# Moving the low halves of six output weights from VectorE to GpSimd, with a new order of the first output units

## The edit

GpSimd makes the six low parts WOL, at the end of its program, in place of VectorE. ScalarE makes the high parts one, two and three at a time in steps 0, 1 and 2, where it made two in each. TensorE's first three units run ahead of the attention work of their step: heads 0 and 1 in step 0, head 2 in step 1, head 3 in step 2, heads 4 to 6 in step 3. Before, heads 1, 2, 3 and 4 ran behind the attention work of steps 0, 1 and 2. The wait on `y1_lo`, one for each head in unit 0, becomes one wait for the count 7 ahead of head 0 of the first three units.

```diff
@@ gpsimd, behind the last turn_parts @@
+        for k in range(6):
+            pool.wait_ge(S("oo_hi"), k + 1)
+            pool.tensor_tensor(WOL[:, k, :], WOR[:, k, :], WOH[:, k, :].bitcast(f32), ALU.subtract) \
+                .then_inc(S("oo_lo"), 1)
@@ tensor, out_odd @@
                     if u < 3:
                         pe.wait_ge(S(f"c_read{u}"), W_OO - OE_TILES)
+                        pe.wait_ge(S("y1_lo"), 7)
...
                 if k == 7:
                     pe.wait_ge(S("last_lo"), b + 1)
-                elif u == 0:
-                    pe.wait_ge(S("y1_lo"), k + 1)
@@ tensor @@
-        UNITS_AHEAD = ((0,), (), (), (5, 6))
-        UNITS_BEHIND = ((1,), (2,), (3, 4), ())
-
-        def first_units(heads):
-
-            for k in heads:
-                for u in range(3):
-                    out_odd(u, [k])
+        FIRST_UNITS = ((0, 1), (2,), (3,), (4, 5, 6))
@@ tensor, turn_steps @@
                 elif not project and i < 4:
-                    first_units(UNITS_AHEAD[i])
+                    for k in FIRST_UNITS[i]:
+                        for u in range(3):
+                            out_odd(u, [k])
...
-                if not project and i < 4:
-                    first_units(UNITS_BEHIND[i])
@@ scalar, turn_steps @@
                 if not project:
-                    for k in (2 * i + 2, 2 * i + 3) if i < 3 else ():
+                    for k in ((2,), (3, 4), (5, 6, 7))[i] if i < 3 else ():
                         weights_high(k)
@@ vector, turn_steps @@
-                for k in (2 * i + 2, 2 * i + 3) if not project and i < 3 else ():
-                    weights_low(k)
...
-        def weights_low(k):
-
-            dve.wait_ge(S("oo_hi"), k - 1)
-            tt(WOL[:, k - 2, :], WOR[:, k - 2, :], WOH[:, k - 2, :].bitcast(f32), ALU.subtract) \
-                .then_inc(S("oo_lo"), 1)
```

## The computation

```python
def odd_layer(x, g_pre, g_post, w_in, b_f, w_out, gq, gk, past_k, past_v, past_logf):
    h = rmsnorm(x, g_pre)
    proj = jnp.einsum('bld,de->ble', h, w_in)
    q, k, v, z, f_logit = jnp.split(proj, ODD_SPLITS, axis=-1)
    yc, k_rows, v_rows, logf_rows = fox_branch(q, k, v, z, f_logit + b_f.astype(f_logit.dtype),
                                               past_k, past_v, past_logf, gq, gk)
    o = jnp.einsum('ble,ed->bld', yc, w_out)
    return x + rmsnorm(o, g_post), k_rows, v_rows, logf_rows
```

## Baseline

| what | before |
|---|---|
| median of 3 runs | 1658.61 us (1658.11 to 1661.35) |
| time of the profiled execution | 1658.61 us |
| its span in the profile | 1656.8 us |
| PE busy | 1584.2 us, 96% |
| PEld busy | 1447.8 us, 87% |
| DVE busy | 794.4 us, 48% |
| ACT busy | 672.8 us, 41% |
| POOL busy | 438.0 us, 26% |
| mean granted clock of TensorE | 0.992 of full speed |

### Profiler output for the unedited kernel

One profiled execution on the slowest core, in us unless ns is written; L12 is line 12 of the kernel. 1 busy time (PEld: TensorE's weight loads), 2 busy tenths in 40 slices (PEclk: granted clock), 3 DMA queues, 4 the chain that ended last, 5 costly groups with the idle time before them and its releaser, 6 DMA issues. The chain is left out here.

```text
span 1656.8 us, 26538 instructions
## 1 busy us (share of the span) xinstructions
PE 1584.2 (96%) x9610; PEld 1447.8 (87%) x9610; DVE 794.4 (48%) x1701; ACT 672.8 (41%) x1249; POOL 438.0 (26%) x252
## 2 busy tenths in 40 slices
PE   5899999997999999999999999999999999999998
PEld 4899999997999999977877899889898988897775
DVE  5755677765785233193131463434344434434433
ACT  6432333322332332363344555444444445444322
POOL 1113445433221112155555231212121121212000
PEclk9999999999999999999999999999999999999999
DMA  5121121311102111125553546442241424123211
GB/s 147 40 67 58 56 69 58 99 44 54 53 25 55 39 39 48 53 98 174 186 178 118 70 74 65 42 61 58 42 75 41 70 35 68 41 67 134 102 67 42
DMA packets 128644, 120.55 MB, mean 73 GB/s; under 512 B 9714, under 2 KB 112532, under 8 KB 128588
## 3 DMA queue, kind: packets, MB, share of 16 engines
q1 hardware_dynamic: 127388, 115.46, 29.1%
q10 hardware_dynamic: 1200, 4.33, 0.7%
HBM read 101.10 MB, written 18.66 MB: 72 GB/s over the span
## 5 line engine op out<-in xcount | busy, mean ns | idle before, releaser
L679 PE MATMUL PB<-HH,WH 128*128 128x352 f32 x1872 | 621.6, 332 | 15.0 <-ACT XR L1183 6.0
L679 PE MATMUL PB<-HH,WL 128*128 128x352 f32 x1872 | 605.2, 323 | 0.0
L679 PE MATMUL PB<-HL,WH 128*128 128x352 f32 x1872 | 604.3, 323 | 0.0
L584 POOL TENSOR_TENSOR WL<-WRAW,WH 128x1024 fp32r<-128x1024 f32 x128 | 314.2, 2455 | 682.1 <-ACT WH L1163 682.0
L679 PEld LDWEIGHTS PB<-HH,WH 128*128 128x128 f32 x1872 | 354.8, 190 | 29.4 <-issue 18.9
L679 PEld LDWEIGHTS PB<-HL,WH 128*128 128x128 f32 x1872 | 355.8, 190 | 0.0
L679 PEld LDWEIGHTS PB<-HH,WL 128*128 128x128 f32 x1872 | 354.6, 189 | 0.0
L1163 ACT ACTIVATE WH<-WRAW 128x1024 fp32r<-128x1024 f32 x128 | 135.0, 1055 | 104.4 <-PE PB L679 70.2
L1599 ACT ACTIVATE SB<-SB,small 128x128 f32<-128x128 f32 (+8 forms) x72 | 53.9, 748 | 78.8 <-DVE small L1626 78.8
L679 PE MATMUL PB<-PT,VTOK 128*128 128x128 f32 (+2 forms) x624 | 81.5, 274 | 0.0
L679 PEld LDWEIGHTS PB<-PT,VTOK 128*128 128x128 f32 (+1 forms) x624 | 78.4, 191 | 1.5
(11 more groups left out here) (259 smaller groups left out, 2358.9 us busy)
## 6 DMA issues: line engine op xcount, KB each, us to landing
WRAW<-in_w_out_even_dram SPq DMA_DIRECT2D x48, 512.0 KB, 3.5
WRAW<-in_w_in_even_dram SPq DMA_DIRECT2D x44, 512.0 KB, 3.8
WRAW<-in_w_in_odd_dram SPq DMA_DIRECT2D x32, 512.0 KB, 8.3
ACSB<-acs_rows SPq DMA_DIRECT2D x16, 528.0 KB, 4.9
NFB<-nf_rows SPq DMA_DIRECT2D x8, 656.0 KB, 3.9
XS<-in_x_prompt_dram SPq DMA_DIRECT2D x8, 512.0 KB, 5.7
X<-in_x_prompt_dram SPq DMA_DIRECT2D x8, 512.0 KB, 5.0
x_rows<-X ACTq DMA_DIRECT2D x8, 512.0 KB, 5.2
```

The lines of the kernel that those rows point to most:

```text
L584: pool.tensor_tensor(WL[:, slot(w), :, :], WRAW[:, slot(w), :, :], WH[:, slot(w), :, :].bitcast(f32), ALU.subtract).then_inc(S("w_low"), 1)
L679: return pe.matmul(out, lhsT, rhs, start=start, stop=stop)
```

## On the chip

Change in run time: +1.4%.

| what | before | after |
|---|---|---|
| median of four executions | 1658.61 us | 1682.92 us (1682.24 to 1685.58) |
| span of the profiled execution | 1656.8 us | 1681.0 us |
| PE busy | 1584.2 us | 1593.9 us |
| POOL busy | 438.0 us | 452.5 us |
| mean granted clock of TensorE | 0.992 | 0.985 |

The changed kernel is slower: the ratio is 1.014, with a 95% interval of 1.0127 to 1.0154. The span is 24.2 us longer. TensorE carries out the same 9,610 matmuls, yet its busy time grew by 9.7 us. That is a first sign that waits are not all of the loss.

What follows compares the result with a forecast made beforehand. TensorE was taken to set the end of the last turn's start: a 6.0 us later start plus 14 us of waits, less the 4 before, makes 16 us of lasting loss. Forecast 1674.5 us, range 1668 to 1681.

Steps and rivals of the forecast that it cites:

- The start of head 0: Start of the last turn: TensorE's head 0 waits for head 6's low part, ending at 1526.63 us, and starts 6.0 us later.
- The ring: Last turn, steps 1 to 3: low weights ahead of attention work make engines wait in turn; TensorE idles 4.8, 5.6, 3.6 us.
- The sum of the waits: Last turn: TensorE's waits sum to 14 us where about 4 stood; with the 6.0 us later start, 16 us.
- The range: Whole kernel: 1668 to 1681 us around 1674.5; slower 0.94, within 0.2% 0.03, faster 0.03.
- GpSimd in place of VectorE: Low parts in the last turn's ring: GpSimd's subtraction takes 2.46 us where VectorE's ended in time to cost 0.77.
- freeing VectorE: Last turn: VectorE, freed of six subtractions, was not what held this stretch back; no size given.
- The other side: Last turn: early low part of head 6 and high copies let heads 0, 1 fill 2.65 us wait: 1656.5; faster 0.03.

## Looking back

### Why the prediction named the waits and missed the clock

The main cause of the slower time is the new order of the first output units. TensorE asks for a low weight part ahead of the attention work of the same step, while the high part that it is made from stands behind that attention work on ScalarE. So TensorE, VectorE, ScalarE and the engine of the low part wait for each other in a ring, once a step. The stretch in which this happens runs from the norm matmul just ahead of head 0's output matmuls to the turn of the 32 sample rows in step 3 of the last turn, 25.5 us in the kernel before. With the new order alone, low parts still on VectorE, it took 12.9 us longer, 7.4 by waits and 5.5 by matmuls that ran slower behind them; the whole change cost 23.5 us there, 14.6 and 8.9, and 24.3 us of time (1658.61 to 1682.92 us).

- **The start of head 0.** The prediction said that TensorE would wait 6.0 us for the low part of head 6, and that the 2.65 us wait a little later would then be past. Right: it waited 5.86 us, head 0 started 0.1 us after that low part ended, and the later wait was gone. With this wait alone in the old kernel the stretch grew by 4.6 us, 3.2 of them by waiting; the forecast's 6.0 less the 2.65 is 3.35.
- **The ring.** The prediction put the waits of steps 1, 2 and 3 at 4.8, 5.6 and 3.6 us, 14 together. They were 4.79, 4.91 and 3.05, 12.75 together. The mechanism was right, and the sizes but for step 2, too large by 0.7 us: it had the square root of the key norms in the ring, which ScalarE had ended at 1545.92 us, before VectorE's row maximum, which ScalarE needs for its next step, was ready at 1546.14.
- **The sum of the waits.** 16 us more waiting was forecast, 14.6 measured.
- **What failed.** The sum held waits only, as if the matmuls between them ran as in the old kernel. They did not. Behind each of the first three waits the granted clock stood at 0.50, 1.2 GHz, and behind the last at 0.54 over 3.4 us; 37 output matmuls of 128x512 took over 0.5 us and started 0.43 us apart in place of 0.23; the small attention matmuls among them slowed as well (eight turns of KALL took 1.80 us in place of 1.09). Without its waits the stretch took 30.4 us against 21.5 before: 8.9 us of the 23.5 that no term of the sum had. With the waits of the changed kernel filled by 74 otherwise useless matmuls it took 1675.79 us, the clock stayed at 1.00, and the stretch shrank by 7.7 us. The Trainium skill, in "TensorE: Matmul & The Clock Gate", section "HAM oscillation — how this bites in real kernels", tells of a kernel whose waits for data let the clock fall each time, so that the work behind each wait ran at half rate; the rows here agree, 0.43 against 0.23 us. In the old trace the one wait of this kind, 2.65 us, had a clock of 1.00 behind it; the prediction gives no reason why this should hold behind waits twice as long.
- **The range.** 1668 to 1681 us has no room for that term, and the kernel took 1682.92. The waits and the clock together, 14.6 + 8.9 + 0.7 us ahead of the stretch, give 1682.8 from 1658.61.
- **GpSimd in place of VectorE.** The prediction took this move as 2.46 us in each pass of the ring. With VectorE's 1.22 us put back into the changed kernel the time was 1677.75 us (1659.53 for the kernel before beside it) and the stretch 5.9 us shorter, half of it waits and half clock. So the engine is a quarter of the loss, and freeing VectorE gave nothing, as forecast: VectorE waited 7.74, 8.54 and 8.61 us in the same steps.
- **The other side.** The prediction named heads 0 and 1 filling the 2.65 us wait, and 1656.5 us. That needed head 6's low part early, which came at 1527.29 us. Even with the old waits in place of the new one, the changed kernel took 1674.34 us, against 1659.53 for the kernel before beside it, since the ring stays, and head 1 then meets a wait of 2.20 us for the low part of its own weights.

What stays open: how the changed kernel would do with only its order put back, so that 12.9 us is what the order costs by itself and not what taking it out would return. That was not run; with GpSimd alone making the low parts in the old kernel there is a cost, 7.05 us in place of 1.20 for three instructions of VectorE, which the full change does not have, so the parts cannot simply be added up (12.9 + 4.6 + 8.0 is 25.5 and not 23.5).

### What to carry to other kernels

Before work on the bounding engine is pulled ahead of other work in its program, follow the input of that work back through the other engines in order: if it hangs on anything that comes behind the pulled work, the move turns slack into a wait for a whole round. A wait of TensorE costs its length and can then cost slow matmuls behind it: here 14.6 us of waits brought 8.9 us more, so a sum of waits is only a lower bound. When a low-priority task goes from VectorE to GpSimd, look at which VectorE instructions will run beside it, and not only at how long it takes.

### What the runs showed of the hardware

- A wait of 2.65 us left TensorE's clock at 1.00 in the kernel before. A wait of 2.66 us in the same place, in the kernel with GpSimd's low parts alone, was followed by 0.59 over the next 4.2 us. From the end of the wait to the end of head 1's output matmuls it was 3.27 us in the one and 4.84 in the other: the same wait can cost nothing or 1.6 us. With the new order alone, a wait of 2.19 us was followed by 0.55 over 3.8 us and one of 1.88 us by 1.00. Windows of PE, first of the kernel before, then of the other:

```profile
1525.60:1530.50 4.90, 4.14 (x23) 1.00 1.03 420
```

```profile
1525.10:1529.30 4.20, 4.11 (x15) 0.59 1.03 419
1529.30:1534.00 4.70, 3.90 (x18) 1.00 1.03 401
```

- VectorE's scalar_tensor_tensor with two inputs in SBUF was held up while GpSimd subtracted: three that take 1.20 us together took 7.05 us beside four GpSimd instructions of 2.47 us, in the old kernel with GpSimd making the low parts. The Trainium skill, in "SBUF — State Buffer", section "Who interferes with whom", says that a VectorE instruction with two SBUF inputs contends with a GpSimd instruction that reads SBUF; this trace agrees, 7.05 against 1.20 us. Beside GpSimd's back-to-back work each of the three, of 0.25 to 0.58 us by itself, took 2.25 to 2.63 us, about as long as one GpSimd instruction.
- The same shows in the kernel before. The VectorE subtraction that ends TensorE's wait of 2.65 us took 2.12 us beside a GpSimd subtraction, where its median is 0.52. First VectorE, then GpSimd:

```profile
1523.33 2.12 DVE L1622 TENSOR_TENSOR NRML<-NRM,NRMH 128x352 fp32r<-128x352 f32 x1 [1.12 <-ACT NRMH L1163]
...
1522.72 2.34 POOL L584 TENSOR_TENSOR WL<-WRAW,WH 128x1024 fp32r<-128x1024 f32 x1
```
